# Last expert stage: eight rows to a partition, one check moved behind the last scatter, and a final norm shared between two engines

## The diff under test

A partition now takes eight neighbouring rows of gate and up of the third layer (16 KB in one run in place of two runs of 8 KB), the router's weights are loaded in the same order, and the norm ahead of the router writes x in that order. TensorE runs all 16 experts of the third layer without a break, counts the last scatter's banks as ended, and makes its check behind them; a copy and reopening of the banks is there for the case that the branch is taken. ScalarE and VectorE make their checks where they did. In the final norm the order of the squares is changed (bank 1, 0, 3, 2, already divided by the width), VectorE multiplies the second half of the tokens by the gain while ScalarE squares, and at the end ScalarE scales one quarter of the output and VectorE another; the output leaves in three stores in place of two.

```diff
@@ -38,7 +38,7 @@
 LAST = (5, 5, 2)
 MORE = T // CAP - 1
 BANKS = 4
-ROWS = 4
+ROWS, LAST_ROWS = 4, 8
 ENDED = (1, 3, 0, 2)
 KEEP = 9
 
@@ -117,6 +117,7 @@
 
 
 NORM_ORDER = ["gv", "ln1_0", "ln2_0", "mem", "ln1_1", "ln2_1", "mix", "gn", "ffn", "final"]
+ROOTS = 2 * len(NORM_ORDER) - 1
 NORM_AT = {name: 2 * (n + 1) for n, name in enumerate(NORM_ORDER)}
 
 
@@ -667,6 +668,12 @@
 
                 for n in ENDED if k == DEPTH else range(2 * TC):
                     pe.matmul(psum[n], lhsT=zeros, rhs=con[:, 0:512], start=False, stop=True).then_inc(phases[k].sem("scattered"), 1)
+
+            def reopen():
+
+                for n in range(2 * TC):
+                    pe.wait_ge(S("taken_out"), n + 1)
+                    pe.matmul(psum[n], lhsT=ident, rhs=W(W_MORE_RING, 4, 512)[:, n, :], start=True, stop=False)
 
             def experts(ph, p, first, end, closing=False):
                 sem, B = ph.sem, ph.base(p)
@@ -844,16 +851,20 @@
                     pe.wait_ge(*by)
                 for m, i in enumerate(ph.on_ring[-RING:]):
                     freed[ph.n0 + ph.chunks - RING + m] = (ph.sem("used"), ph.before["used"] + i + 1)
-                early = N_EXP - LAST[k]
-                experts(ph, None, 0, early)
+                early = N_EXP if k == DEPTH else N_EXP - LAST[k]
+                experts(ph, None, 0, early, closing=(k == DEPTH))
                 fills = pe.value_load(fullest[0:1, 0:1])
                 with pe.If(fills > CAP):
-                    experts(ph, None, early, N_EXP)
+                    if k < DEPTH:
+                        experts(ph, None, early, N_EXP)
+                    else:
+                        reopen()
                     extras[k].again(pe, experts)
                     close(k)
                 with pe.Else():
                     extras[k].skip(pe, "used gathered t_full pick_turned")
-                    experts(ph, None, early, N_EXP, closing=True)
+                    if k < DEPTH:
+                        experts(ph, None, early, N_EXP, closing=True)
                 if k < 2:
                     at = len(emptied["v"]) - BANKS
                     for j in range(at, at + BANKS):
@@ -1326,6 +1337,8 @@
                 with act.If(fills > CAP):
                     experts(phases[k], None, early, N_EXP)
                     extras[k].again(act, experts)
+                    if k == DEPTH:
+                        act.wait_ge(phases[k].sem("scattered"), 4 * (k + 2))
                 with act.Else():
                     extras[k].skip(act, ("silu hT y xe" if k == 2 else "silu hT y pickT xe"))
                     experts(phases[k], None, early, N_EXP)
@@ -1488,9 +1501,13 @@
                 act.copy(x_hi[:, c, :], x[:, c, :]).then_inc(S("x_hi"), 1)
             routed(3)
             expert_layer(2)
-            for k, n in enumerate(ENDED):
-                act.wait_ge(phases[2].sem("scattered"), 4 * 2 + k + 1)
-                act.activation(W(W_MORE_RING, 4, 512)[:, n, :], psum[n], ACT.Square, accum_out=att_sum[:, n:n + 1]).then_inc(S("squared"), 1)
+            for k, n in enumerate((1, 0, 3, 2)):
+                act.wait_ge(phases[2].sem("scattered"), 4 * 2 + ENDED.index(n) + 1)
+                if k >= TC:
+                    act.wait_ge(S("weighted"), k - TC + 1)
+                act.activation(W(W_MORE_RING, 4, 512)[:, n, :], psum[n], ACT.Square, scale=D ** -0.5, accum_out=att_sum[:, n:n + 1]).then_inc(S("squared"), 1)
+            act.wait_ge(S("rstd"), ROOTS)
+            act.activation(x[:, 1, 0:512], x[:, 1, 0:512], ACT.Copy, scale=rstd[:, 1:2]).then_inc(S("out_1"), 1)
 
 
         @block.vector
@@ -1561,12 +1578,13 @@
             def in_order(ap, j):
                 return ap.rearrange("p (n j) -> p n j", j=j)
 
-            def to_rows(dst, src, scalar, param, op1):
+            def to_rows(dst, src, scalar, param, op1, j):
 
                 for half in range(2):
                     cs = slice(half * 512, (half + 1) * 512)
-                    ins = dve.scalar_tensor_tensor(out=by_rows(dst[:, cs], ROWS), in0=in_order(src[:, cs], ROWS), scalar=scalar,
-                                                   in1=in_order(param[:, cs], ROWS), op0=ALU.mult, op1=op1)
+                    to = by_rows(dst[:, cs], j) if j == ROWS else by_rows(dst, j)[:, half * 64:(half + 1) * 64, :]
+                    ins = dve.scalar_tensor_tensor(out=to, in0=in_order(src[:, cs], j), scalar=scalar,
+                                                   in1=in_order(param[:, cs], j), op0=ALU.mult, op1=op1)
                     ins.then_inc(S("norm" if half else "dve_step"), 1)
                 counted["dve_step"] += 1
 
@@ -1598,7 +1616,7 @@
                         dve.scalar_tensor_tensor(out=dst[:, c, :], in0=dst[:, c, :], scalar=rstd[:, c:c + 1], in1=b,
                                                  op0=ALU.mult, op1=ALU.add).then_inc(S("norm"), 1)
                     else:
-                        to_rows(dst[:, c, :], via[:, c, :], rstd[:, c:c + 1], b, ALU.add)
+                        to_rows(dst[:, c, :], via[:, c, :], rstd[:, c:c + 1], b, ALU.add, ROWS)
 
             def halves(of, width):
                 return lambda c, half: of[:, c, half * width // 2:(half + 1) * width // 2]
@@ -1612,7 +1630,7 @@
                     if c == 0 and ready is not None:
                         dve.wait_ge(*ready)
                     if by_row:
-                        to_rows(dst(c), src(c), rstd[:, c:c + 1], g, ALU.mult)
+                        to_rows(dst(c), src(c), rstd[:, c:c + 1], g, ALU.mult, LAST_ROWS)
                     else:
                         dve.scalar_tensor_tensor(out=dst(c), in0=src(c), scalar=rstd[:, c:c + 1], in1=g,
                                                  op0=ALU.mult, op1=ALU.mult).then_inc(S("norm"), 1)
@@ -1856,7 +1874,13 @@
                 fills = dve.value_load(fullest[0:1, 0:1])
                 with dve.If(fills > CAP):
                     experts(phases[k], None, early, N_EXP)
+                    if k == DEPTH:
+                        dve.wait_ge(phases[k].sem("scattered"), 4 * (k + 1))
+                        for n in range(2 * TC):
+                            dve.tensor_copy(W(W_MORE_RING, 4, 512)[:, n, :], psum[n]).then_inc(S("taken_out"), 1)
                     extras[k].again(dve, experts)
+                    if k == DEPTH:
+                        dve.wait_ge(phases[k].sem("scattered"), 4 * (k + 2))
                 with dve.Else():
                     extras[k].skip(dve, "h pick pickg shift" + (" pickT slot_gate y_lo" if k == 2 else ""))
                     experts(phases[k], None, early, N_EXP)
@@ -2097,18 +2121,29 @@
             count = route_2(3)
             expert_layer(2, count)
             dve.wait_ge(S("prm0_in"), 112)
-            for c in range(TC):
-                dve.wait_ge(S("squared"), counted["squared"] + 3 + c)
-                step(dve.tensor_tensor(var8[:, c:c + 1], att_sum[:, 2 * c:2 * c + 1], att_sum[:, 2 * c + 1:2 * c + 2], ALU.add))
-                variance(slice(c, c + 1), var8[:, c:c + 1], RMS_EPS, 1.0 / D)
-                wait_rstd()
-                for half in range(2):
-                    cs = slice(half * 512, (half + 1) * 512)
-                    ins = dve.scalar_tensor_tensor(out=x[:, c, cs], in0=psum[2 * c + half], scalar=rstd[:, c:c + 1], in1=prm[:, 0, 0, cs],
-                                                   op0=ALU.mult, op1=ALU.mult)
-                    ins.then_inc(S("norm" if half else "dve_step"), 1)
-                counted["dve_step"] += 1
-                dve.wait_ge(S("dve_step"), counted["dve_step"])
+
+            def mean_square(c):
+                dve.wait_ge(S("squared"), counted["squared"] + 2 * c + 2)
+                dve.tensor_scalar(var8[:, c:c + 1], att_sum[:, 2 * c:2 * c + 1], att_sum[:, 2 * c + 1:2 * c + 2], RMS_EPS, ALU.add, ALU.add).then_inc(S("var"), 1)
+
+            def final(half):
+
+                cs = slice(half * 512, (half + 1) * 512)
+                dve.scalar_tensor_tensor(out=x[:, 0, cs], in0=psum[half], scalar=rstd[:, 0:1], in1=prm[:, 0, 0, cs],
+                                         op0=ALU.mult, op1=ALU.mult).then_inc(S("out_0"), 1)
+
+            for n in (3, 2):
+                cs = slice((n - 2) * 512, (n - 1) * 512)
+                dve.wait_ge(phases[2].sem("scattered"), 4 * 2 + ENDED.index(n) + 1)
+                dve.tensor_tensor(x[:, 1, cs], psum[n], prm[:, 0, 0, cs], ALU.mult).then_inc(S("weighted"), 1)
+            mean_square(0)
+            dve.wait_ge(S("rstd"), ROOTS - 1)
+            final(1)
+            mean_square(1)
+            final(0)
+            dve.wait_ge(S("weighted"), 2)
+            dve.wait_ge(S("rstd"), ROOTS)
+            dve.tensor_scalar(x[:, 1, 512:D], x[:, 1, 512:D], rstd[:, 1:2], None, ALU.mult).then_inc(S("out_2"), 1)
 
 
         @block.gpsimd
@@ -2147,9 +2182,8 @@
                 pool.dma_start(br[:, c, :], bc(a["b_router"])).then_inc(S("br_in"), 16)
```

(19 more changed lines are left out.)

## What the kernel has to compute

```python
def _rmsnorm(x, g):
    y = x * lax.rsqrt(jnp.mean(x * x, axis=-1, keepdims=True) + 1e-6)
    return y * g

h = _rmsnorm(x, g_ffn)                        # 256 x 1024
grp_p = softmax(h @ w_rg + b_rg)              # 4 groups; 1 is chosen
exp_logits = h @ w_re + b_re                  # 4 experts in it; 2 are chosen
...
for g in range(4):                            # 4 experts in each group, D_FF = 512
    a = einsum('td,edf->tef', t, w_gate[g])
    u = einsum('td,edf->tef', t, w_up[g])
    hid = silu(a) * u * combine[:, g, :, None]
    out = out + einsum('tef,efd->td', hid, w_down[g])
x = x + out
return _rmsnorm(x, g_final)
```

## The kernel as it stood

| | |
|---|---|
| time, median of 3 | 1793.98 us (1789.02 to 1794.0) |
| profiled execution, its own time | 1794.69 us |
| its span | 1792.8 us |
| PE busy | 1697.9 us (95%) |
| DVE, ACT, POOL busy | 320.9, 278.3, 66.0 us |
| mean granted TensorE clock | 0.99 of full speed |
| DMA, mean | 335 GB/s, 600.03 MB |
| GB/s in the steady slices of the two first expert stages | 426 to 429 |
| GB/s in slices 37 to 39 of 40 (third expert stage) | 421, 421, 421 |

### Profiler output for the unedited kernel

One profiled execution on the slowest core, in us unless ns is written; L12 is line 12 of the kernel. 1 busy time (PEld: TensorE's weight loads), 2 busy tenths in 40 slices (PEclk: granted clock), 3 DMA queues, 4 the chain that ended last, 5 costly groups with the idle time before them and its releaser, 6 DMA issues.

```text
span 1792.8 us, 18699 instructions
## 1 busy us (share of the span) xinstructions
PE 1697.9 (95%) x8160; PEld 853.4 (48%) x8160; DVE 320.9 (18%) x755; ACT 278.3 (16%) x523; POOL 66.0 (4%) x94
## 2 busy tenths in 40 slices
PE   8999999989988999999998998899999999999996
PEld 6764443333322776544333333256654454566553
DVE  1440000000000325100000000031213132322222
ACT  2301110101000222111010101023140110221211
POOL 4000000000000101000000000040000000100000
PEclk9999999999999999999999999999999999899998
DMA  9869999999999936899999999994333426389995
GB/s 329 317 235 370 427 428 428 428 426 427 427 426 416 346 120 258 350 427 428 428 427 429 427 427 428 418 332 171 141 131 132 160 94 252 123 363 421 421 421 229
DMA packets 89072, 600.03 MB, mean 335 GB/s; under 512 B 5696, under 2 KB 14624, under 8 KB 51856
## 3 DMA queue, kind: packets, MB, share of 16 engines
q1 hardware_dynamic: 84800, 586.41, 80.5%
q0 software_dynamic: 4176, 12.25, 2.0%
HBM read 597.59 MB, written 1.05 MB: 334 GB/s over the span
## 4 chain that ended last, share of the span: by engine, by line
PE 60%; DMA 19%; issue 18%; DVE 1%; ACT 1%; POOL 0%; POOLq 0%; SPq 0%; DVEq 0%
PE psum L701 25%; PE psum L498 15%; DMA ring<-in_w_gate_dram 12%; PE psum L530 8%; DMA ring<-in_w_up_dram 4%; DMA ring<-in_w_down_dram 3%; PE psum L689 2%; PE psum L734 2%; PE psum L537 2%; PE psum L560 1%; PE psum L490 1%; PE psum L656 1%; PE psum L573 1%; PE psum L588 1%; PE psum L755 1%
## 5 line engine op out<-in xcount | busy, mean ns | idle before, releaser
L701 PE MATMUL psum<-ring,xT 128*64 128x512 f32 (+1 forms) x2160 | 450.8, 565 | 45.0 <-DMA ring<-in_w_up_dram 23.7
L701 PEld LDWEIGHTS psum<-ring,xT 128*64 128x64 f32 x2160 | 155.0, 138 | 313.8 <-issue 276.8
L498 PE MATMUL psum<-ring,xT 128*128 128x512 f32 x592 | 258.5, 593 | 2.2 <-DVE work L1982 1.5
L701 PE MATMUL psum<-ring,work 128*64 128x512 f32 x1056 | 237.0, 597 | 9.5 <-DMA ring<-in_w_down_dram 8.1
L498 PEld LDWEIGHTS psum<-ring,xT 128*128 128x128 f32 x592 | 111.1, 190 | 136.9 <-issue 133.5
L1838 DVE TENSOR_TENSOR work<-work,psum 128x512 f32<-128x512 f32 (+1 forms) x48 | 43.4, 903 | 649.6 <-PE psum L701 649.6
L701 PEld LDWEIGHTS psum<-ring,work 128*64 128x64 f32 x1056 | 76.0, 138 | 157.3 <-issue 138.8
L530 PE MATMUL psum<-xT,ring 128*128 128x256 f32 x512 | 113.3, 380 | 1.5 <-DVE xT L1530 1.5
L1304 ACT COPY work<-psum 128x512 f32<-128x512 f32 (+1 forms) x48 | 24.7, 515 | 541.3 <-PE psum L755 541.3
L530 PEld LDWEIGHTS psum<-xT,ring 128*128 128x128 f32 x512 | 96.1, 190 | 15.0 <-DVE xT L1530 1.9
L1210 ACT ACTIVATE work<-psum 128x512 f32<-128x512 f32 (+1 forms) x87 | 50.3, 591 | 241.3 <-PE psum L498 122.8
(11 more groups left out here) (254 smaller groups left out, 1198.8 us busy)
## 6 DMA issues: line engine op xcount, KB each, us to landing
ring<-in_w_up_dram SPq DMA_DIRECT2D x59, 2048.0 KB, 24.2
ring<-in_w_gate_dram SPq DMA_DIRECT2D x54, 2048.0 KB, 22.6
ring<-in_w_down_dram SPq DMA_DIRECT2D x52, 2048.0 KB, 24.1
ring<-in_w_in_dram SPq DMA_DIRECT2D x16, 2048.0 KB, 9.5
ring<-in_w_exp_up_dram SPq DMA_DIRECT2D x16, 2048.0 KB, 19.2
ring<-in_w_exp_down_dram SPq DMA_DIRECT2D x11, 2048.0 KB, 21.2
work<-in_w_gate_dram SPq DMA_DIRECT2D x10, 2048.0 KB, 18.5
work<-in_w_down_dram SPq DMA_DIRECT2D x10, 2048.0 KB, 19.9
```

What stands on the lines that cost most here:

```text
L498: ins = pe.matmul(b[:, cols_at[0]:cols_at[1]], lhsT=lhsT(c), rhs=rhs(c), start=(c == order[0]), stop=(c == order[-1]))
L701: ins = pe.matmul(to[part * CAP:(part + 1) * CAP, 0:n], lhsT=lhsT, rhs=w[:, half * n:(half + 1) * n], start=first, stop=last)
```

## Measured

The kernel needs nearly the same time, 0.24% less.

The changed kernel took 1788.6 us (median of 7 executions, 1786.19 to 1790.68) where the kernel before took 1793.41 us beside it: a ratio of 0.9976, 95% interval 0.9964 to 0.9987, or 4.3 us faster. The profiled execution took 1786.81 us, with a span of 1785.1 us.

A forecast was written before the change was run, and what follows sets the result against it. The prediction took TensorE to set the pace in the third expert stage, with DMA filling ahead. It summed 1794.0 - 6.7 (check) - 1.5 (tail) = 1785.8 us, predicting 1786 us, 8 times in 10 between 1781.5 and 1790.

The forecast's parts named there:

- The step that failed: Third expert stage: without the check behind expert 13, TensorE's 3.77 us standstill and slower matmuls go, 6.7 us, all on the path.
- the margin: Third expert stage: gate of expert 15 lands near 1755.3 us, about 0.4 us after TensorE would ask for it.
- The step on the rows: Gate and up loads, third stage: eight rows reach 428 GB/s, stream ends 2 to 2.5 us earlier; worth nothing alone, prevents waits.
- The term for the tail: Final norm and stores: sharing two scalings of 1.41 us brings the last store forward about 1.8 us; net 1.5 us.
- the one allowed for: Tail: a third store gives back some of the 1.8 us from sharing the scalings, leaving 1.5 us.
- The rival: Third expert stage: TensorE overtakes the stream, waits some 2 us, clock falls to half; about 1798 us; chance of slower 0.04.

## Review

### Why the forecast held in kind and overshot in size

The prediction was 1786 us, 8.2 us below the kernel before, within 1781.5 to 1790. Measured were 1788.6 us, inside the range, but 4.3 to 4.8 us faster and not 8.2 (1793.41 - 1788.6 is 4.8; the ratio 0.9976 gives 4.3).

The main cause of the gain is what the prediction named: TensorE no longer stops behind expert 13 of the third stage. Before, it stood still there for 3.77 us, its granted clock went to half (1.2 GHz), and the next 48 matmuls took 8.28 us in place of 5.35. With that check put back alone the changed kernel took 1791.62 us where the kernel before took 1791.14 us beside it, a ratio of 0.9998 (0.9989 to 1.0007), against 0.9976 and 0.9973 for the whole change. The Trainium skill, "Runtime: NRT & Kernel Launch", section "Instruction fetch mechanics", says that a taken branch to a target outside the blocks already held forces a fetch by DMA before execution goes on. The trace agrees: a packet of 0.02 MB on an instruction queue falls into the standstill, 0.5 us after TensorE stopped, and 0.1 us after it in the kernel with the check put back. With TensorE's check left out of the third stage, two such packets fewer were moved, 68 in place of 70. Whether the load of the count has a share in the 3.77 us was not taken apart.

The step that failed is the size of this term, which the prediction counted in full: 6.7 us, "all on the path". The removal of 3.8 + 2.9 = 6.7 us of TensorE's time shortened the stage, from its first gather to its last down product, from 213.0 us to 207.7 us twice, and to 208.5, 208.5 and 208.9 us in three more kernels without the stop (the changed one with the old norm and its stores, with two stores, and with no check on TensorE): 4.1 to 5.3 us. The rest went into waits for weights, 1.2 to 2.5 us in all.

What was wrong is the margin. The prediction counted back from the end of the stream and put the landing of expert 15's gate piece near 1755.3 us, 0.4 us later than TensorE would ask for it. In the trace of the kernel before it was issued at 1730.58 us and landed 26.8 us later, at 1757.4 us. Without the stop TensorE would have asked at about 1754.6 us (an estimate: the down product of expert 13 at 1747.57, 3.4 us to the next matmuls, 3.6 us for the 32 of the up piece). So the piece was 2.8 us late and not 0.4. Eight rows brought its landing, counted from the first gather, from 193.9 to 192.3 us, 1.6 us; 1.2 us were left, and the changed kernel waited 1.15 us there. All five kernels without the stop waited 1.15 to 1.24 us for this piece, and four of them 0.21 to 1.25 us for the up piece of expert 14 as well.

The 6.7 us were also the price in one execution. With the check put back the stop and the slower matmuls behind it cost 3.32 and 1.72 us, 5.0 us.

The step on the rows was right in sign and kind. By themselves they are worth nothing that the runs show: with the check put back the ratio was 0.9998, and the stage was 1.4 us shorter than before, less than the 1.7 us by which the stop itself cost less. But they keep the gain from being lost: with four rows put back alone the stage took 210.8 us, TensorE waited 3.35 us, and the ratio was 0.9993 (0.9983 to 1.0002). The five kernels with eight rows and no stop gained 4.8 us in the stage on average; with four rows the move of the check brings 2.3 us, and the rows let the other 2.5 us through. Their size was a little high: the stream went from 421 to 425 GB/s and not to 428. Down pieces, a third of the bytes, still go in runs of 8 KB; that this is the missing part was not tried.

The term for the tail, 1.5 us, failed for another reason than the one allowed for. The shared norm ended 1.73 us sooner, as summed. But the tail stayed at 16.3 us (15.7 us in a second run), because the span ended 5.5 and 4.9 us behind the last scaling in place of 3.75. It isn't the third store: with two stores it was still 5.1 us. The prediction's sentence that the check "runs beside the norm and the stores and costs nothing" is what fell. With the check behind expert 13 the same norm and stores gave a tail of 15.0 us, and with no check on TensorE in the third stage 15.1 us; in both the span ended 4.3 us behind the last scaling. So the moved check takes back 0.6 to 1.3 us of the norm's gain by the traces; the ratios are too wide to show it. The other 0.6 us behind the last scaling (4.3 in place of 3.75) stay without it and were not taken apart. In the changed kernel packets of the instruction queues come where they hadn't: one of 0.02 MB 2.1 us ahead of the first store, and one of 0.02 MB and one of 0.01 MB while the stores run. With the check behind expert 13 there is none, with no check one of 0.01 MB. How they hold the stores is open: with three stores and the check behind the scatter the issue of a small store took 1.3 to 1.9 us in place of 0.54 us, but with two stores both issues took 0.35 us and they still landed after 4.6 and 3.8 us, where stores of this size had taken 2.6 us before the change.

The sum with measured terms: 4.8 us from the stage and 0 to 0.6 us from the tail, 4.8 to 5.4 us, against 4.3 and 4.8 us by the two ratios. The 7.7 us between the first two spans would have confirmed the forecast falsely; 2.4 us of it were there at the entry of the stage, 1.9 us of that already in an unchanged part.

The rival, that TensorE overtakes the stream and its clock falls with the waits, came half true: it did overtake it, but after waits of 1.15 us, and of 1.43 and 1.19 us with four rows put back, the granted clock stayed at 1.00.

### What to carry to other kernels

A stop on the busiest engine is worth its own length only up to the slack of the next one in line: before counting it in full, lay the arrival of each remaining piece beside the moment at which it would be asked for. A branch that is moved off the path still loads its instructions somewhere, here beside the last stores. And when two spans differ by more than the medians, compare a row well upstream of the change first.

### What the runs showed of the hardware that was not expected

The check cost TensorE 2.5 to 3.8 us of standstill, by place and by execution. In the first two expert stages the 48 matmuls behind it took 12.04, 12.22 and 13.32 us after standstills of 3.11, 2.84 and 3.19 us, but 10.52 us after one of 2.55 us, as long as elsewhere in the stage (10.47 us). In the standstill of 3.77 us the granted clock fell only 1.0 us before TensorE started again, so that what was lost was work and not idle time. Stores of 0.5 MB that landed 2.6 us behind their issue took 2.9 and 4.0 us in the kernel with the old norm and the check behind the scatter, where instruction loads came around them.
